# Two moved waits, and the weight sums of the gate pieces on VectorE

### Which function is being tuned?

```python
def token_mixers(x, ...):
    h = rmsnorm(x, norm_g)
    aq, ak, av, ao, ai, af, bq, bk, bv, cq, ck, cv, gates = jnp.split(h @ w_in, IN_SPLITS, axis=-1)
    ...   # gated mLSTM (a), banded attention (b), differential attention (c)
    bq, bk = rmsnorm(heads(bq, 8)), rmsnorm(heads(bk, 8))       # cq and ck likewise
    g = jax.nn.sigmoid(gates).reshape(Bn, S, 3, D_MODEL)
    y = g[..., 0, :] * (ha @ w_br[0]) + g[..., 1, :] * (hb @ w_br[1]) + g[..., 2, :] * (hc @ w_br[2])
    return y @ w_o

x = x + token_mixers(x)                    # x: 256 tokens x 1024, float32
x = x + hier_moe(rmsnorm(x, norm2_g))      # 32 experts of width 256, two for each token
```

### Which lines change?

For each gate piece, the two sums that GpSimd made in the slot before (`s1` and the difference written over `quarter(i, 1, 0)`) are made by VectorE, in the same function as the other two. GpSimd keeps the 128-column sum of two shared products (line 852). TensorE's wait for `ig_v_step` 8 moves from slot 9 to slot 12. In the one slot that is quartered and follows a normed piece that is not (slot 19, `heads_first`), TensorE does the two own products first, the head sums between them, and then the shared products, which now wait for ScalarE's reading of the head sums; ScalarE makes the reciprocal roots ahead of the copy of the shared products.

```diff
--- before.py
+++ after.py
@@ -838,14 +838,6 @@
                         pool.wait_ge(bank_free[(i - 1) % 2], freed(i - 1))
                         pool.tensor_tensor(out_gate[:, g], out_gate[:, g], ga[:, 256 * g:256 * g + 256].unsqueeze(1).to_broadcast([P, TT, 256]),
                                            ALU.mult).then_inc(outgate_ready, 1)
-                    if i + 1 in gate_pieces:
-                        g, b = gate_pieces.index(i + 1), piece_block[i + 1]
-                        s1 = quarters_of(i + 1)[:, 0]
-                        pool.wait_ge(block_in[home[b]], 16 * turn_of(b))
-                        pool.wait_ge(piece_done, i)
-                        pool.tensor_tensor(s1, quarter(i + 1, 1, 0), quarter(i + 1, 1, 1), ALU.add).then_inc(w_sums_p, 1)
-                        pool.wait_ge(w_sums_p, 2 * g + 1)
-                        pool.tensor_tensor(quarter(i + 1, 1, 0), quarter(i + 1, 0, 0), quarter(i + 1, 1, 0), ALU.subtract).then_inc(w_sums_p, 1)
                     if i in gate_pieces:
                         g = gate_pieces.index(i)
                         pool.wait_ge(shared_read, quartered.index(i) + 1)
@@ -989,7 +981,8 @@
                     if i - 1 in quartered and PIECES[i - 1][1] == "ao":
                         act.wait_ge(z_ready, quartered.index(i - 1) + 1)
                         act.activation(result_of(i - 1), result_of(i - 1), ACT.Sigmoid).then_inc(bank_free[(i - 1) % 2], 1)
-                    if i in quartered:
+                    heads_first = i - 1 in norm_pieces and i - 1 not in quartered
+                    if i in quartered and not heads_first:
                         q = quartered.index(i)
                         act.wait_ge(shared_done, q + 1)
                         if q >= 2:
@@ -1009,6 +1002,12 @@
                         steps += 1
                         act.wait_ge(a_step, steps)
                         act.activation(rs_w[j % 2], rs_w[j % 2], ACT.Exp, scale=-0.5).then_inc(rs_ready, 1)
+                    if i in quartered and heads_first:
+                        q = quartered.index(i)
+                        act.wait_ge(shared_done, q + 1)
+                        if q >= 2:
+                            act.wait_ge(z_ready, q - 1)
+                        act.copy(shared_of(i)[:, 0:3 * P], shared_bank(i)[:, 0:3 * P]).then_inc(shared_read, 1)
                     if i == IG + 1:
 
                         act.wait_ge(ig_v_step, 3)
@@ -1126,7 +1125,12 @@
                     s1, s2, s4 = (quarters_of(i)[:, j] for j in range(3))
                     if i in gate_pieces:
                         g = gate_pieces.index(i)
+                        b = piece_block[i]
+                        dve.wait_ge(block_in[home[b]], 16 * turn_of(b))
+                        dve.wait_ge(piece_done, i - 1)
+                        dve.tensor_tensor(s1, quarter(i, 1, 0), quarter(i, 1, 1), ALU.add).then_inc(w_sums_p, 1)
                         dve.wait_ge(w_sums_p, 2 * g + 1)
+                        dve.tensor_tensor(quarter(i, 1, 0), quarter(i, 0, 0), quarter(i, 1, 0), ALU.subtract).then_inc(w_sums_p, 1)
                         dve.tensor_tensor(s2, s1, quarter(i, 0, 0), ALU.subtract).then_inc(w_sums_v, 1)
                         dve.wait_ge(w_sums_v, 2 * g + 1)
                         dve.tensor_tensor(s4, quarter(i, 0, 1), s2, ALU.subtract).then_inc(w_sums_v, 1)
@@ -1735,7 +1739,7 @@
                         else:
                             pe.wait_ge(par_ready, 2)
                         if shared_bank(i) is sum_ps:
-                            pe.wait_ge(shared_read, sum(p <= i for p in quartered))
+                            pe.wait_ge(shared_read, sum(p < i or p == i and i - 1 in quartered for p in quartered))
                         pe.matmul(sum_ps[:, :], c("blocks"), sq[j % 2], start=True, stop=True).then_inc(ss_done, 1)
 
                 for i in range(NP + DRAIN + 1):
@@ -1744,7 +1748,7 @@
                         for j in range(3):
                             ins = pe.matmul(outT_ps[:, 4 * j:4 * j + 4], t5hot[0:T5_BUCKETS, P * j:P * j + P], t5[:, :], start=True, stop=True)
                         ins.then_inc(t5_ps, 1)
-                    if i == IG + 3:
+                    if i == U0:
                         pe.wait_ge(ig_v_step, 8)
                     unit_steps(i)
                     if i < NP:
@@ -1780,8 +1784,23 @@
                                 pe.wait_ge(h_sums_ready, 4)
                             else:
                                 pe.wait_ge(shared_read, q)
+                            heads_first = i - 1 in norm_pieces and i - 1 not in quartered
+
+                            def own_products():
+
+                                pe.wait_ge(bank_free[i % 2], freed(i - 2))
+                                product(ps[:, 0:P], quarter(i, 0, 1), h[1][0])
+                                if heads_first:
+                                    head_sums(i)
+                                if i == IG - 1:
+                                    pe.wait_ge(bank_free[IG % 2], freed(IG - 2))
+                                    input_gates()
+                                product(ps[:, P * (2 - swap):P * (3 - swap)], quarter(i, 1, 1), h_sums[:, 3])
+
+                            if heads_first:
+                                own_products()
                             if shared_bank(i) is sum_ps:
-                                pe.wait_ge(rs_ready, sum(p <= i - 2 for p in norm_pieces))
+                                pe.wait_ge(rs_ready, sum(p <= i - 2 + heads_first for p in norm_pieces))
                             product(shared_ps[0], quarter(i, 0, 0), h[0][0])
                             if i == IG + 1:
                                 fold_gates()
@@ -1791,18 +1810,15 @@
                                 pe.wait_ge(w_sums_d, 4 * q + 2)
                             product(shared_ps[1 + swap], s1, h_sums[:, 0])
                             product(shared_ps[2 - swap], quarter(i, 1, 0), h_sums[:, 2]).then_inc(shared_done, 1)
-                            pe.wait_ge(bank_free[i % 2], freed(i - 2))
-                            product(ps[:, 0:P], quarter(i, 0, 1), h[1][0])
-                            if i == IG - 1:
-                                pe.wait_ge(bank_free[IG % 2], freed(IG - 2))
-                                input_gates()
-                            product(ps[:, P * (2 - swap):P * (3 - swap)], quarter(i, 1, 1), h_sums[:, 3])
+                            if not heads_first:
+                                own_products()
                             if kind == "gate":
                                 pe.wait_ge(w_sums_v, 2 * n + 2)
                             else:
                                 pe.wait_ge(w_sums_d, 4 * q + 4)
                             product(ps[:, 3 * P:4 * P], s2, h_sums[:, 1])
-                            head_sums(i)
+                            if not heads_first:
+                                head_sums(i)
                             ins = product(ps[:, P * (1 + swap):P * (2 + swap)], s4, h[1][1])
                         elif kind == "value":
                             for k in range(KD):
```

### What did one profiled run look like?

The page is one execution under the profiler, slowest core; times in us unless marked ns, Lnnn a source line. Parts: engine busy times, 40 slices in busy tenths (PEclk is TensorE's granted clock), DMA queues, the critical chain, the costliest instruction groups (busy, mean ns, idle before and its releaser), DMA issues.

```text
span 567.2 us, 10336 instructions
## 1 busy us (share of the span) xinstructions
PE 548.2 (97%) x4136; PEld 401.6 (71%) x4136; DVE 254.0 (45%) x720; ACT 125.9 (22%) x325; POOL 84.1 (15%) x78
## 2 busy tenths in 40 slices
PE   7999799999989999999999999999999999999995
PEld 4889799998769999999886557545555454444441
DVE  3499967787567766663111145331111121222112
ACT  3102113436544222412000126011111111111101
POOL 0022901100122444450032000000000000000000
PEclk9999989999999999999999999999999999999999
DMA  9985514443043333445959908799999999999982
GB/s 273 317 303 201 186 69 150 150 149 116 34 150 103 119 123 122 147 167 195 411 214 411 422 18 298 309 424 418 419 422 420 419 420 420 420 421 420 419 360 79
DMA packets 41472, 150.85 MB, mean 266 GB/s; under 512 B 6300, under 2 KB 8908, under 8 KB 29004
## 3 DMA queue, kind: packets, MB, share of 16 engines
q1 hardware_dynamic: 40640, 149.51, 67.8%
q10 hardware_dynamic: 780, 0.62, 0.3%
HBM read 149.07 MB, written 1.05 MB: 265 GB/s over the span
## 4 chain that ended last, share of the span: by engine, by line
PE 85%; DMA 6%; DVE 4%; issue 2%; ACT 1%; SPq 0%; POOL 0%; DVEq 0%; POOLq 0%; ACTq 0%
PE piece L1773 11%; PE sum_ps L599 8%; PE score L599 7%; PE piece L1849 7%; PE piece L1826 7%; PE sum_ps L1773 7%; PE piece L1907 5%; DMA gates<-in_w_e_up_dram 5%; PE score L652 4%; PE piece L670 4%; PE outT_ps L652 4%; PE piece L1771 3%; PE value_ps L1773 2%; PE score L1654 2%; PE sum_ps L1771 1%
## 5 line engine op out<-in xcount | busy, mean ns | idle before, releaser
L629 DVE COPY work<-score 128x256 f32<-128x256 f32 x8 | 3.4, 425 | 59.7 <-PE score L622 59.7
L629 DVE COPY work<-sum_ps 128x256 f32<-128x256 f32 x8 | 3.4, 425 | 58.0 <-PE sum_ps L622 58.0
L1773 PE MATMUL piece<-mid,expert 128*128 128x128 f32 x240 | 28.9, 275 | 0.0
L1826 PE MATMUL piece<-mid,stream 128*128 128x256 f32 x128 | 28.4, 381 | 0.5 <-DVE mid L1115 0.5
L1773 PEld LDWEIGHTS piece<-mid,expert 128*128 128x128 f32 x240 | 27.9, 192 | 0.5 <-issue 0.5
L1849 PE MATMUL piece<-mid,stream 128*128 128x256 f32 x128 | 28.0, 379 | 0.0
L1826 PEld LDWEIGHTS piece<-mid,stream 128*128 128x128 f32 x128 | 24.1, 190 | 3.9 <-issue 0.7
L588 DVE COPY work<-stream 128x256 f32 x56 | 12.6, 289 | 31.4 <-issue 31.4
L1849 PEld LDWEIGHTS piece<-mid,stream 128*128 128x128 f32 x128 | 24.2, 190 | 3.3
L670 PE MATMUL piece<-work 64*128 64x512 f32 x52 | 25.8, 615 | 0.3 <-ACT work L661 0.3
L826 POOL TENSOR_TENSOR early<-work,mid 128x512 f32<-128x512 f32 x8 | 10.9, 1363 | 87.7 <-ACT mid L1011 87.7
(11 more groups left out here) (417 smaller groups left out, 1314.3 us busy)
## 6 DMA issues: line engine op xcount, KB each, us to landing
stream<-in_w_in_dram SPq DMA_DIRECT2D x10, 2048.0 KB, 8.0
early<-in_w_e_gate_dram SPq DMA_DIRECT2D x11, 1024.0 KB, 18.2
early<-in_w_e_down_dram SPq DMA_DIRECT2D x11, 1024.0 KB, 27.3
expert<-in_w_in_dram SPq DMA_DIRECT2D x5, 2048.0 KB, 7.9
mid<-in_w_e_gate_dram SPq DMA_DIRECT2D x9, 1024.0 KB, 14.6
stream<-in_w_e_down_dram SPq DMA_DIRECT2D x8, 1024.0 KB, 23.2
expert<-in_w_e_up_dram SPq DMA_DIRECT2D x7, 1024.0 KB, 13.9
early<-in_w_e_up_dram SPq DMA_DIRECT2D x7, 1024.0 KB, 26.0
```

The costliest lines, as they stand in the source:

```text
L1773: ins = pe.matmul(out, w_part[:, k, :], h_part[:, k, :], start=(k == 0), stop=(k == 3))
L1826: ins = pe.matmul(ps[:, SEQ * half:SEQ * half + SEQ], w[:, k, P * ch:P * ch + P], hT[:, k, :], start=(k == 0), stop=(k == KD - 1))
```

### What were the times without the change?

| what | value |
| --- | --- |
| time, median of 3 runs | 568.92 us (568.83 to 569.63) |
| profiled execution, its own time | 568.97 us |
| profiled execution, span | 567.2 us |
| PE busy | 548.2 us (97%) |
| DVE busy | 254.0 us (45%) |
| ACT busy | 125.9 us (22%) |
| POOL busy | 84.1 us (15%) |
| granted TensorE clock, mean over the span | 0.992 |
| chain that ended last | PE 85%, DMA 6%, DVE 4%, issue 2%, ACT 1% |
| PE idle between 60 and 290 us, by what it waited for | DVE st L1202 3.8 us, POOL early L826 2.4 us, ACT work L988 0.9 us |

### Did it help?

Faster: a run takes 1.1% less time than it did.

| | before | changed |
| --- | --- | --- |
| time, median of 4 runs | 569.27 us (568.83 to 570.72) | 562.95 us (562.32 to 564.08) |
| ratio, 95% interval | 1 | 0.9887 (0.9861 to 0.9913) |
| profiled execution, its own time and span | 568.97 us, 567.2 us | 564.08 us, 562.2 us |
| granted TensorE clock over the span | 0.992 | 0.993 |
| POOL busy | 84.1 us | 51.1 us |

The kernel became faster by 1.1% (0.9 to 1.4%). The profiled execution of the changed kernel is the slowest of its four.

The account below looks back on a forecast made before the run. TensorE was taken as the bound from slot 9 to the experts. Slot 9 gave 3.8 + 1.7 - 0.3 = 5.2 us, slot 19 and the gate sums 0, hence 563.7 us, range 562.0 to 565.8.

Parts of the forecast that it names:

- Slot 9: Wait for copied sums moved to slot 12: gains 3.8 us idle plus 1.7 low clock, less 0.3 idle left, 5.2 us.
- the second term: First 24 matmuls after slot 9's wait took 4.42 us against 2.68 one piece later, at lower granted clock: 1.74 us.
- No stall in piece 10: VectorE had caught up by 75 us, so TensorE was expected not to stall in piece 10.
- Slot 19, with its own products and the head sums first: TensorE's idle moves from slot 20 into slot 19, with the same price: 0 us, at best 1.5 us gained.
- The gate sums: Gate pieces: two added operations of about 0.7 us fit VectorE's 7 to 8 us slot, ready before TensorE wants them: 0 us.
- The gain reaches the end: Experts' transfers wait for TensorE's progress, so the gain should last to the kernel's end.
- The case for the other side: Slots 20 to 28: fuller VectorE costs 0.7 us in each of eight, slot 19 low clock twice: 569.5 us; slower 0.03.

### Why was the prediction right?

**Main cause.** TensorE stood for 3.8 us in slot 9 of the projection's loop for sums that VectorE copies out of PSUM and that TensorE needs nothing of before slot 12, and ran at half clock for a while after it (a granted clock of 0.54 over the next 3.5 us). With only that wait moved to slot 12 the kernel took 563.57 us against 568.91, a ratio of 0.990 (0.988 to 0.992); with the whole change, 562.95 against 569.27, a ratio of 0.989 (0.986 to 0.991). The difference between the two ratios is inside their intervals.

**Slot 9: forecast 5.2 us, as 3.8 of idle plus 1.7 of low clock less 0.3 of a new wait.** The mechanism holds, and the traces show each term: the idle of 3.83 us is gone, the clock stays at 1.00, and the new wait, for the first weight sums of piece 9, is 0.28 us. Piece 10 starts at 73.47 us and not at 78.68, 5.21 us earlier, but that this meets the forecast to a hundredth is luck: 0.29 us of it was there before slot 9, in code that the change does not touch, and slot 9 itself gave 4.92 us. The sum was some 0.3 us too high, as it let the 24 matmuls of piece 9 take 2.68 us; beside the new wait they took 3.18 at full clock. That the second term is the clock was read from two rows (24 matmuls in 4.42 us, then the same 24 in 2.68) and is now tested: with eight idle-filling matmuls ahead of the unmoved wait the clock stayed at 1.00, the 24 took 2.94 us and the kernel 567.11 us against 568.91 (ratio 0.996, 0.994 to 0.997). So 1.48 of the 1.74 us were the clock, and the other 0.26 stays behind a wait at full clock. The page "TensorE: Matmul & The Clock Gate" of the Trainium skill, in its part on the clock gate, says that the array runs at either 1.2 or 2.4 GHz by how busy it has recently been; the trace of the kernel before agrees: its pairs of 128x128 matmuls start 0.43 us apart behind the idle of slot 20 (170.54, 170.97) and 0.22 us apart one slot earlier (158.24, 158.46).

The forecast said that nothing reads the copy before slot 12. That is so for TensorE; VectorE itself reads it at once (L1204, at 70.67 us). And the forecast did not ask why VectorE was behind. Its four weight sums ahead of the copy took 1.22 to 1.34 us each, the first three wholly beside GpSimd's multiplications (L862, until 70.00 us); the next four of the same shape, with GpSimd idle, took 0.68 to 0.69. No run took GpSimd away there, so how much of the 3.8 us it made is not shown.

**No stall in piece 10.** Right: VectorE had its first two sums of piece 10 ready at 73.44 us, and TensorE waits for nothing more before the head sums at 137.28 us.

**Slot 19, with its own products and the head sums first: forecast 0, at best 1.5 us.** The mechanism is as forecast. The head sums come early, but ScalarE is in the exponentials of the attention unit, its roots end 1.3 us after those, and TensorE stands for 2.25 us (forecast 164.2 - 161.9 = 2.3) where it stood for 2.39 in the next slot. Alone, the new order gave 568.48 us, a ratio of 0.999 (0.997 to 1.001). Whether the clock falls behind this idle, which the forecast left open for the changed kernel and took as given for the one before, differs from execution to execution: the stretch of slots 19 and 20 takes 15.4 to 15.7 us with the clock low and 14.0 to 14.1 with it full, in either order.

**The gate sums: forecast 0.** Alone they gave 569.09 us against 568.91, a ratio of 1.000 (0.999 to 1.001), and the gate stretch kept its 84.55 us to a hundredth. VectorE took over 24 operations of 128x512, about 0.7 us each and so some 17 us, but in that stretch it was busy for 56.3 us after 52.6 before, 3.7 us more, because its other operations became shorter; GpSimd fell from 36.0 to 6.7 us. Groups of the gate stretch before (xcount | busy, mean ns | idle):

```profile
L848 POOL TENSOR_TENSOR stream<-stream 128x512 f32<-128x512 f32 x7 | 10.0, 1426 | 0.5
L1171 DVE TENSOR_TENSOR gates<-work,mid 128x128 f32<-128x128 f32 x12 | 7.4, 617 | 0.0
L1159 DVE TENSOR_TENSOR gates<-piece,work 128x384 f32<-128x384 f32 x12 | 6.6, 546 | 0.0
```

and in the changed kernel, where L1163 is the old L1159 and L1175 the old L1171:

```profile
L1163 DVE TENSOR_TENSOR gates<-piece,work 128x384 f32<-128x384 f32 x12 | 6.6, 547 | 0.0
L1175 DVE TENSOR_TENSOR gates<-work,mid 128x128 f32<-128x128 f32 x12 | 3.4, 281 | 0.0
```

The add with both inputs in SBUF fell from 617 to 281 ns, the one with an input in PSUM stayed at 546. In the kernel before that add took 0.28 us at 205.15 us, with GpSimd idle, and 0.86 us at 210.07 us, beside a GpSimd addition of weight quarters (209.51 to 210.78 us). That agrees with the Trainium skill's page "SBUF — State Buffer", section "Who interferes with whom": a VectorE instruction with two SBUF inputs contends with a GpSimd instruction that reads SBUF. Taking GpSimd away freed time that VectorE had to spare, and so bought nothing.

**The gain reaches the end.** Right: the first branch product starts 264.69 - 259.53 = 5.16 us earlier (0.29 of it from before slot 9), and the span of the profiled execution is 5.0 us shorter.

**What was a little off.** The time is 0.7 us under the forecast of 563.7, inside the range; between the medians the gain is 6.3 us where 5.2 were forecast. The profile that the sum started from is one run with the low clock in slot 20, and the forecast kept that price in the changed kernel; the runs of the changed kernel seem to have paid it in some cases only (granted clock 0.993 and 0.994 at 564.08 and 563.43 us, 0.997 and 0.998 at 562.32 and 562.48). With the idle of slot 19 filled, all four runs lay between 561.85 and 562.38 us at 0.999. Likewise the low clock behind slot 9's idle, counted as 1.7 us, was 1.90 and 2.99 us in two other profiles with that wait in place. That this accounts for all of the 0.7 us is likely but not shown, as it is smaller than the intervals. The case for the other side was also summed wrong: 0.7 us in each of eight slots is 5.6 us, and 1.7 us of low clock on top of it gives 571.0 us and not 569.5. Neither part of it came about.

### What carries over to other kernels?

A TensorE wait is worth its idle and the slow matmuls behind it: compare the same group of matmuls right after the idle and one piece later, and add the difference (a little too much: 1.74 us by this comparison in slot 9, 1.48 when the clock was kept up). Ask of each wait what on that engine first reads the data, or first overwrites the buffer from which they are copied, and put it there; one line moved gave the gain here. Bringing one producer forward (the head sums) gains nothing while the engine that must read it is in other work, and shifting operations between VectorE and GpSimd gains nothing while TensorE waits for neither.

### What did the runs show of the hardware?

An idle of 2.4 us on TensorE was followed by the low clock in two profiles (the kernel before, 0.58 over the next 3.5 us, and the one with slot 9's idle filled, 0.57) and not in two others with the same idle at the same place (the wait of slot 9 moved alone, 1.00; the gate sums alone, 1.00). The idle of 2.25 us in the new order was followed by it in both profiles that had it (the changed kernel, 0.52 over the next 3.5 us, and the new order alone). The idle of 3.8 us in slot 9 was followed by it in all three profiles that had it, at prices of 1.74, 1.90 and 2.99 us. So a single profile does not tell whether such an idle costs the clock, nor how much; more traces do, and the mean granted clock of every run is a hint. Matmuls whose result nothing reads kept the clock at 1.00 in both places where they were tried, worth 1.8 us of median in slot 9 and nothing beyond the intervals in slot 19.
